# A two-block network on eight cores: the DRAM scratch of the running sums is laid out as (head, 512)

**Profiler page.** The page is one execution under the profiler, slowest core; times in us unless marked ns, Lnnn a source line. Parts: engine busy times, 40 slices in busy tenths (PEclk is TensorE's granted clock), DMA queues, the critical chain, the costliest instruction groups (busy, mean ns, idle before and its releaser), DMA issues.

```text
span 921.8 us, 12094 instructions; the slowest of 8 cores (906.1 to 921.8 us)
## 1 busy us (share of the span) xinstructions
PE 838.8 (91%) x4679; PEld 616.8 (67%) x4679; DVE 480.9 (52%) x1024; ACT 360.7 (39%) x711; POOL 47.5 (5%) x112
## 2 busy tenths in 40 slices
PE   7999979889796896999998999899999999999954
PEld 6887657667564675788888555599999859432311
DVE  5868957668665665655888488524220025201001
ACT  6266655666655766443231366631001110101100
POOL 1000000030000300200000100000000000000000
PEclk8888878799897998999999999999999999999999
DMA  7275788989898985332269962279989989999995
GB/s 239 71 81 91 57 87 84 85 74 76 72 77 86 98 72 84 92 92 95 69 198 334 335 229 69 97 245 338 315 284 300 326 291 331 325 340 325 331 331 206
DMA packets 48745, 168.95 MB, mean 183 GB/s; under 512 B 5552, under 2 KB 6064, under 8 KB 48688
## 3 DMA queue, kind: packets, MB, share of 16 engines
q1 hardware_dynamic: 45584, 158.94, 52.0%
q0 software_dynamic: 2240, 7.34, 22.8%
q10 hardware_dynamic: 864, 1.90, 0.7%
HBM read 167.83 MB, written 0.33 MB: 182 GB/s over the span
## 4 chain that ended last, share of the span: by engine, by line
PE 56%; DMA 29%; ACT 6%; DVE 5%; issue 3%; POOL 1%; SPq 0%; ACTq 0%; DVEq 0%; POOLq 0%
DMA DB<-cum 22%; PE pb L998 12%; PE pb L1006 8%; PE pb L831 6%; PE pb L832 6%; PE pb L833 6%; PE pb L1171 4%; DMA wb<-in_ffn_out 2%; ACT LL L1356 2%; DMA raw<-in_ffn_out 2%; DMA wb<-in_ffn_b 2%; PE pb L1122 2%; PE pb L1088 2%; PE pb L1057 1%; PE pb L1186 1%
## 5 line engine op out<-in xcount | busy, mean ns | idle before, releaser
L831 PE MATMUL pb<-XR,wr 128*128 128x512 f32 x344 | 153.2, 445 | 0.0
L832 PE MATMUL pb<-XL,wr 128*128 128x512 f32 x344 | 145.8, 424 | 0.0
L833 PE MATMUL pb<-XR,wl 128*128 128x512 f32 x344 | 145.2, 422 | 0.0
L1843 DVE TENSOR_TENSOR LL<-LL,CB 128x1024 f32<-128x1024 f32 (+1 forms) x64 | 48.5, 820 | 73.8 <-ACT LL L1365 73.8
L1584 DVE TENSOR_TENSOR wl<-raw,wr 128x1024 fp32r<-128x1024 f32 (+1 forms) x60 | 72.2, 1203 | 26.3 <-ACT wr L1296 26.1
L831 PEld LDWEIGHTS pb<-XR,wr 128*128 128x128 f32 x344 | 72.8, 212 | 18.1 <-issue 4.2
L1296 ACT ACTIVATE wr<-raw 128x1024 fp32r<-128x1024 f32 (+1 forms) x60 | 62.2, 1037 | 54.0 <-PE pb L833 51.3
L833 PEld LDWEIGHTS pb<-XR,wl 128*128 128x128 f32 x344 | 72.2, 210 | 15.8
L832 PEld LDWEIGHTS pb<-XL,wr 128*128 128x128 f32 x344 | 72.6, 211 | 14.3 <-issue 0.6
L998 PE MATMUL pb<-XW,wb 128*128 128x130 f32 x640 | 74.2, 275 | 2.4 <-DVE SG L1972 1.6
L998 PEld LDWEIGHTS pb<-XW,wb 128*128 128x128 f32 x640 | 72.7, 190 | 3.1 <-DVE SG L1972 2.0
(11 more groups left out here) (395 smaller groups left out, 1316.8 us busy)
## 6 DMA issues: line engine op xcount, KB each, us to landing
raw<-in_ssm_in SPq DMA_DIRECT2D x40, 512.0 KB, 13.0
wb<-in_mix_rows SPq DMA_DIRECT2D x26, 512.0 KB, 5.8
wb<-in_ffn_in SPq DMA_DIRECT2D x24, 512.0 KB, 11.4
wb<-in_ffn_out SPq DMA_DIRECT2D x17, 512.0 KB, 15.8
wb<-in_ffn_a SPq DMA_DIRECT2D x17, 512.0 KB, 18.7
DB<-cum POOLq DMA_DIRECT2D x28, 256.0 KB, 15.6
wb<-in_mla_in SPq DMA_DIRECT2D x11, 512.0 KB, 10.4
raw<-in_ssm_out_a SPq DMA_DIRECT2D x8, 512.0 KB, 3.5
```

Of the source, the lines that this page charges most:

```text
L831: e.matmul(o, r, xr, start=first, stop=False)
L832: e.matmul(o, r, xl, start=False, stop=False)
L833: return e.matmul(o, l, xr, start=False, stop=last)
L1843: m = e.tensor_tensor(x, x, CB[g % 2][:, OFF[k]:OFF[k] + d].unsqueeze(1).to_broadcast([128, 2, d]), ALU.mult)
```

**Old kernel.**

| | before |
|---|---|
| time, median of 3 runs | 920.31 us (918.25 to 922.98) |
| profiled execution, span of the slowest core | 921.8 us (cores: 906.1 to 921.8 us) |
| PE busy | 838.8 us (91%) |
| DVE busy | 480.9 us (52%) |
| ACT busy | 360.7 us (39%) |
| POOL busy | 47.5 us (5%) |
| DMA moved | 168.95 MB, mean 183 GB/s |
| queue q0 (DMAs of GpSimd) | 2240 packets, 7.34 MB, 22.8% of 16 engines |
| queue q1 (DMAs of SyncE) | 45584 packets, 158.94 MB, 52.0% of 16 engines |

**Computes.**

```python
# first block, layer 0
proj = h @ w_in
z, xBC, dt_raw = split(proj, [D_INNER, D_INNER + CONV_DIM])
xBC = silu(causal_depthwise_conv(xBC, conv_w, conv_b))
dt = softplus(dt_raw + dt_bias)
cum = cumsum(dt_c * A_g, axis=1)             # one running sum for each head
seg = cum[:, :, None] - cum[:, None, :]
L = exp(where(causal, seg, -inf))            # decay between two positions, a head
CB = einsum('btgn,bsgn->btsg', C_c, B_c)
y = einsum('btsg,btsgh,bsgh,bsghp->btghp', CB, L, dt_c, x_c)   # (+ the state between chunks)
# then: y * silu(z), norm by group, out projection; attention with shared latent K/V;
# second block: swiglu, a mixer of spatial gating and short convolution, swiglu, norm
```

**Modification.**

`cum` lies as (head, 512) in place of (quarter, head, 128). The store becomes four DMAs, one for each quarter of the sequence, each with 32 runs of 512 bytes; it was one DMA with 128 runs of 512 bytes. The spread of a head reads one run of 2 KB for each partition; it read four runs of 512 bytes for each. The semaphore of the stores counts to 64.

```diff
-    cum = nc.dram_tensor("cum", (1, 4, 32, 128), F32, kind="Internal").ap()
+    cum = nc.dram_tensor("cum", (32, 512), F32, kind="Internal").ap()
...
             if j == unit["ssm_in", 2] + 1:
                 w.wait_ge(s_cm, 1)
-                e.dma_start(cum[0].rearrange("a b c -> (a b) c"), CM[:, :]).then_inc(s_cumout, 16)
+                for q in range(4):
+                    e.dma_start(cum[:, 128 * q:128 * q + 128], CM[32 * q:32 * q + 32, :]).then_inc(s_cumout, 16)
...
             if h == 4:
-                w.wait_ge(s_cumout, 16)
+                w.wait_ge(s_cumout, 64)
                 w.wait_ge(s_nct, 1)
                 w.wait_ge(s_chl, 1)
             if h >= 6:
                 w.wait_ge(s_ll, h - 1)
-            e.dma_start(DB[h % 2][:, :].rearrange("p (a b) -> p a b", a=4),
-                        cum[:, :, h, :].to_broadcast([128, 4, 128])).then_inc(s_db[h % 2], 16)
+            e.dma_start(DB[h % 2][:, :], cum[h:h + 1, :].to_broadcast([128, S])).then_inc(s_db[h % 2], 16)
```

**Estimate beforehand.** The spreading DMA was taken to bound 98 to 358 us, then TensorE. Gains of 20 to 36 us there and up to 8 at its end, less some 5, gave 18 to 39, likeliest 28: 892 us, range 876 to 908.

**After the run.** Faster: a run takes 7.5% less time than it did.

| | before | after |
|---|---|---|
| time, median of the comparison | 921.64 us | 852.96 us |
| ratio after / before | | 0.9249, 95% interval 0.9194 to 0.9304 |
| profiled execution, slowest core | 921.8 us | 850.9 us |
| cores, profiled execution | 906.1 to 921.8 us | 841.8 to 850.9 us |
| PE busy | 838.8 us (91%) | 824.9 us (97%) |

The account below looks back on a forecast made before the run.

Parts of the forecast that it names:

- What bounds the stretch: From 98 to 358 us the spreading DMA sets the pace, 71.3% of the chain; afterwards the period passes to TensorE.
- the number of runs: Limit of the spread's DMA: 512 runs before, 128 after, so a landing of 6 to 9 us instead of 15.7.
- forecast landing of 6 to 9 us: Time from a spread's issue to its landing after the change, 15.7 us before; ScalarE then stops waiting 90.2 us for DB.
- own other side: Spread limited by bytes or 128 partitions reading one address: landing near 15.7 us, 923 us; within 0.5% had chance 0.07.
- TensorE's idle time: Most that can go: 36.2 us from 98 to 358 us and 8.1 us behind the last head.
- 16 us off for the clock: From 98 to 358 us, 223.8 us of TensorE work at 0.87 become 240 us at 0.81, leaving 20 us gain.
- 5 us of new short waits: Loss of some 5 us to waits on VectorE and ScalarE, which stay in order, taken off the gain.
- storing the sums by four DMAs in place of one: The four stores come before the spreads, issued at 55 us and read at 90 us, so cost nothing on the path.

**Why the direction was right and the size wrong.**

**The main cause.** The four pieces of a head's running sums lay 16,384 bytes apart in DRAM, and 128 partitions read each of them. At that distance the 256 KB of a spread took 15.7 us; at 16,896 bytes, with nothing else changed but the padding and the store's view of it, they took 5.6 us, and the kernel took 853.4 us (0.9264 of the kernel before, 0.9223 to 0.9305) instead of 922.7 us on the same chip. The change, which puts the pieces side by side, gives 5.1 us and 852.96 us. The spread, the DMA that lays a head's running sums on all 128 partitions, led the order of the work: ScalarE waited for it 90.2 us in 26 waits between 85 and 365 us, and TensorE 36.1 us for ScalarE. After the change the first wait is gone and the second is 0.7 us.

**What bounds the stretch: right.** The prediction said that the landing of the spread sets the pace and that TensorE takes over. DMA was 71.3% of the chain from 85 to 370 us; after the change TensorE is busy for 259.0 of 260 us. When every second spread of the changed kernel was held back by five small DMAs (12.4 us in the mean), with landings of 4.6 us and weight loads of 3.6 us, the time went back to 934.5 us, against 929.9 us for the kernel before on that chip. So the lateness of the data is enough to cost all of it, and the faster weight loads (13.0 to 4.0 us) bring nothing while it is late.

**Why the spread was slow: wrong.** The prediction took the number of runs, 512 against 128, as the limit, because the weight queue moved twice the bytes in a fifth of the engine time with runs of 4 KB. That comparison changed two things at once: the weights also come from many places, the spread from four. With 512 runs of 512 bytes, laid 768 bytes apart, a spread landed in 5.1 us and the kernel took 849.45 us, so run length from 512 bytes to 2 KB makes no measurable difference here. The Trainium skill, "DMA: Bandwidth & Descriptors", Specifications, puts the smallest transfer for full rate at 512 bytes; these landings agree. The forecast landing of 6 to 9 us came out near (5.1 us) by luck: its mechanism isn't there. The prediction's own other side, a limit by "128 partitions reading the same address", names something real: with all 512 reads on one piece of 512 bytes the landing was 16.2 us and the time 922.98 us. It named this as a reason why nothing would be won, and didn't see that where the pieces lie can change it.

That the four places share one port or bank of the memory, as the single one does, is inferred from this likeness; no counter of the memory was read, no distance between 1,280 and 16,384 bytes nor one above 16,896 was tried, and all eight cores read at once in every run, so what one core alone would see stays open. The Trainium skill, the same page, Latency and other measured facts, tells of copies that slow from 207 GB/s at a row distance of 512 KiB to 103 GB/s at 4 and 8 MiB, supposes channel aliasing, and restores the rate with 4 KiB of padding but not with 192 bytes. Here the distance is 16 KiB, within one partition's read, and 512 bytes are enough.

**What TensorE's work costs once it bounds: the term that was mis-sized.** The prediction let at most TensorE's idle time go, 36.2 us in the stretch and 8.1 us at its end, and then took 16 us off for the clock: it priced the 223.8 us of work at a granted clock of 0.87 as 240 us at 0.81, since core 7 had 0.81 where TensorE ran without a gap. (With its 5 us of new short waits its terms add up to 15 to 39 us; it wrote 18 to 39.) Measured on the same core, the stage behind starts 80.3 us earlier. The windows from the start of the span to that start, core 7 before and after, then core 0 before and after:

```profile
0.00:378.10 378.10, 329.16 (x1455) 248.94 (x1456) 259.05 (x388) 226.62 (x415) 39.88 (x86) 0.85 0.76 89
0.00:297.80 297.80, 291.58 (x1454) 220.94 (x1455) 258.42 (x388) 223.79 (x415) 33.97 (x86) 0.99 0.42 113
```

```profile
0.00:364.20 364.20, 311.01 (x1455) 234.08 (x1456) 258.89 (x388) 225.80 (x415) 40.38 (x86) 0.92 0.71 93
0.00:298.30 298.30, 292.07 (x1455) 220.91 (x1456) 258.30 (x388) 223.72 (x415) 34.01 (x86) 0.99 0.43 113
```

On core 7 the idle time of TensorE fell by 42.7 us (48.9 to 6.2), nearly all that the prediction allowed at most, and its busy time for the same work by 37.6 us (329.2 to 291.6). Nothing of the second part was in the forecast; it had the opposite sign there, 16 us of loss. On core 0, which never had 0.81 there, idle time fell by 47.0 us and busy time by 18.9 us. By the difference, half of core 7's second part is the 0.81 that only cores 6 and 7 had and that stood elsewhere in the kernel after, and nothing here ties that to the change; the other half goes with the gaps. The gain of the kernel doesn't hang on where the 0.81 stood: an execution of the kernel before in which no core had a mean clock under 0.952 took 922.67 us (core 7 above: 0.933 and 921.8 us). Where 5 us of new short waits were expected, TensorE was idle for 1 us from 98 to 358 us.

The half that all cores share is half speed behind the gaps. Windows of 2 us of the kernel before, core 0 (PEclk is third from the end, the first busy time is that of PE):

```profile
208.00:210.00 2.00, 1.76 (x8) 1.13 (x6) 0.00 (x0) 2.00 (x6) 0.75 (x1) 1.00 0.26 96
210.00:212.00 2.00, 0.00 (x0) 0.00 (x0) 0.63 (x1) 1.98 (x5) 0.37 (x1) 1.00 1.32 59
212.00:214.00 2.00, 0.58 (x5) 0.61 (x6) 2.00 (x4) 1.99 (x4) 0.38 (x1) 0.98 0.90 18
214.00:216.00 2.00, 2.00 (x6) 1.53 (x5) 2.00 (x5) 1.71 (x3) 0.00 (x0) 0.50 1.17 25
216.00:218.00 2.00, 2.00 (x8) 1.59 (x7) 1.96 (x4) 0.62 (x1) 0.00 (x0) 0.67 0.89 18
218.00:220.00 2.00, 2.00 (x10) 1.68 (x9) 1.93 (x3) 0.00 (x0) 0.00 (x0) 1.00 0.51 23
```

TensorE stops for 3.66 us, waiting for the transposes' input, and the work behind the gap runs at 0.50, which is 1.2 GHz of 2.4, in full from 214 to 216 us and in part until 218. A stop of 2.3 us at 191 us had 0.50 behind it as well. The chain of waits runs through the spreads there and not through TensorE, so the half speed lengthened little; but it is part of the busy time of 223.8 us from which the forecast was worked out, and it goes with the gaps. So the work is shorter once it bounds than its busy time before. The kernel with the late spreads shows the same on core 0: no matmul from 190 to 198 us, and 0.50 from 194 to 202 us.

The 0.81 was not a price that steady work always pays. It stood on cores 6 and 7 only; the other six had 1.00 from 60 to 98 us, busy without a gap. It also costs less than the clock says: matmuls of 128x512 began every 0.262 us at 0.81 (core 7 before, at 88 us) and every 0.227 us at 1.00 (core 7 after), 16% more and not 23%. Core 0 of the kernel before:

```profile
60.00:98.00 38.00, 37.98 (x180) 28.52 (x179) 34.51 (x48) 28.13 (x53) 1.49 (x2) 1.00 0.70 85
98.00:358.00 260.00, 210.95 (x951) 155.19 (x951) 175.59 (x246) 161.77 (x301) 31.67 (x59) 0.90 0.75 82
```

The prediction read one core, the slowest of one execution, and took its clock for a rule. In the kernel after, cores 6 and 7 have it at another time (core 6):

```profile
600.00:650.00 50.00, 50.00 (x449) 50.00 (x448) 6.19 (x23) 7.52 (x25) 0.00 (x0) 1.00 0.99 307
650.00:700.00 50.00, 50.00 (x304) 37.33 (x303) 14.92 (x64) 5.36 (x11) 0.00 (x0) 0.93 0.97 314
700.00:750.00 50.00, 50.00 (x248) 24.30 (x248) 7.72 (x25) 3.94 (x5) 0.00 (x0) 0.81 0.99 327
```

These two cores end at 850.7 and 850.9 us, the other six by 844.0 us: some 7 of the 9 us that core 7 gives back. What brings it was not tried. The Trainium skill, "TensorE: Matmul & The Clock Gate", Seeing it yourself, describes a current limiter that holds 13/16 (0.81) on a whole die once three of its cores run dense matmuls; the level agrees, but here it stood on two cores of a die of four, while the other two were at 1.00 in just as steady work.

**What was right beside it.** The prediction said that storing the sums by four DMAs in place of one costs nothing on the path. With one store DMA and the padded layout the time is 853.4 us, with four stores and the new layout 852.96 us.

**What to carry to other kernels.**

When many partitions read the same few pieces of DRAM, look at the distance between the pieces before their length: a distance of exactly 16 KB made four places as slow as one here, and 512 bytes of padding cured it. Before a rate is explained by one difference to a faster transfer, list what else differs. When a wait on the critical path goes, price the work that then bounds at the clock that most cores had where they were busy without a gap: its busy time before holds half-speed stretches that vanish with the gaps.

**What the runs showed of the hardware.**

- 256 KB, read by 128 partitions from DRAM on GpSimd's queue (medians of one core each; cores of one run differ by 1 us and more): 5.1 and 5.4 us as 128 runs of 2 KB, 5.5 us as 256 runs of 1 KB, 5.1 us as 512 runs of 512 bytes 768 bytes apart, 5.6 us 16,896 bytes apart, but 15.7 us 16,384 bytes apart and 16.2 us from one place of 512 bytes.
- Beside a slow transfer of that kind others land late: weight loads of 512 KB after 13.0 us beside it and after 4.0 us beside the fast one.
- A chain of five GpSimd DMAs of 32 bytes, each waited for, took 11.0 to 14.0 us.
- Matmuls of 128x512 with fp32r operands began every 0.227 us at a granted clock of 1.00, every 0.262 us at 0.81 and every 0.427 us at 0.50.
